# Sixteen cache-to-output copies moved from the prompt stick-breaking stage to the feed-forward stage, on one Trainium2 core

**Profiler page.** One profiled execution on the slowest core, in us unless ns is written; L12 is line 12 of the kernel. 1 busy time (PEld: TensorE's weight loads), 2 busy tenths in 40 slices (PEclk: granted clock), 3 DMA queues, 4 the chain that ended last, 5 costly groups with the idle time before them and its releaser, 6 DMA issues. The chain is left out here.

```text
span 2075.6 us, 31713 instructions
## 1 busy us (share of the span) xinstructions
PE 1897.7 (91%) x11702; PEld 1606.7 (77%) x11702; DVE 995.9 (48%) x1976; ACT 591.1 (28%) x982; POOL 116.0 (6%) x210
## 2 busy tenths in 40 slices
PE   6999999998787767888877999999999999999996
PEld 5777779998454444565647889999999999999995
DVE  5203441000563854555547455465455546545547
ACT  4221001111854752333323133221231122123113
POOL 0000000000101101232200001000000000000000
PEclk9999999999988877999988999999999999999998
DMA  5444448411715706999955514221021022102102
GB/s 213 165 170 165 165 170 318 154 44 54 184 14 174 259 1 225 344 340 353 332 191 189 190 30 139 62 61 31 29 61 40 20 61 61 33 27 61 41 11 104
DMA packets 134911, 274.09 MB, mean 132 GB/s; under 512 B 23625, under 2 KB 76506, under 8 KB 130778
## 3 DMA queue, kind: packets, MB, share of 16 engines
q1 hardware_dynamic: 113434, 154.33, 22.4%
q0 software_dynamic: 21376, 118.38, 16.0%
HBM read 243.24 MB, written 78.97 MB: 155 GB/s over the span
## 5 line engine op out<-in xcount | busy, mean ns | idle before, releaser
L2035 DVE TENSOR_TENSOR tl_x<-tl_x,tl_ps 128x512 f32<-128x512 f32 (+1 forms) x198 | 135.0, 686 | 195.7 <-PE tl_ps L2250 192.8
L497 PE MATMUL tl_ps<-tl_T_lo,tl_up_hi 128*128 128x364 f32 (+1 forms) x1008 | 222.2, 329 | 0.0
L497 PE MATMUL tl_ps<-tl_T_hi,tl_up_lo 128*128 128x364 f32 (+1 forms) x1008 | 222.2, 329 | 0.0
L497 PE MATMUL tl_ps<-tl_T_hi,tl_up_hi 128*128 128x364 f32 (+1 forms) x1008 | 222.2, 329 | 0.0
L497 PEld LDWEIGHTS tl_ps<-tl_T_hi,tl_up_hi 128*128 128x128 f32 x1008 | 174.9, 188 | 1.4
L497 PEld LDWEIGHTS tl_ps<-tl_T_hi,tl_up_lo 128*128 128x128 f32 x1008 | 174.8, 188 | 0.0
L497 PEld LDWEIGHTS tl_ps<-tl_T_lo,tl_up_hi 128*128 128x128 f32 x1008 | 174.7, 188 | 0.0
L466 PE MATMUL fr_ps<-fr_w_hi,h_hi 128*128 128x512 f32 x384 | 153.9, 401 | 0.0
L466 PE MATMUL fr_ps<-fr_w_lo,h_hi 128*128 128x512 f32 x384 | 152.5, 397 | 0.0
L466 PE MATMUL fr_ps<-fr_w_hi,h_lo 128*128 128x512 f32 x384 | 152.5, 397 | 0.0
L2250 PE MATMUL tl_ps<-tl_dn_lo,tl_f_hi 128*128 128x512 f32 x360 | 140.3, 390 | 0.0
(11 more groups left out here) (300 smaller groups left out, 3415.9 us busy)
## 6 DMA issues: line engine op xcount, KB each, us to landing
out_s<-in_cache POOLq DMA_DIRECT2D x8, 4080.0 KB, 20.6
all_lead<-in_w_up SPq DMA_DIRECT2D x44, 512.0 KB, 4.7
fr_raw<-in_w_in POOLq DMA_DIRECT2D x9, 2048.0 KB, 9.3
pg_pages<-in_pool SPq DMA_DIRECT2D x64, 256.0 KB, 4.4
pg_pages<-in_pool POOLq DMA_DIRECT2D x64, 256.0 KB, 4.6
sm_pages<-in_pool POOLq DMA_DIRECT2D x64, 256.0 KB, 4.9
sm_pages<-in_pool SPq DMA_DIRECT2D x64, 256.0 KB, 4.7
zs<-fr_zt SPq DMA_DIRECT2D x48, 256.0 KB, 2.0
```

The costliest lines, as they stand in the source:

```text
L497: last = pe.matmul(out[:, n * 512:n * 512 + b - a], lhs, rhs[:, a:b], start=(i == 0), stop=(i == len(pairs) - 1))
L2035: dve.tensor_tensor(x, x, banks[m % len(banks)][0:n, :], ALU.add).then_inc(added, 1)
```

**Old kernel.**

| | us |
|---|---|
| median of 3 runs | 2077.32 (2076.27 to 2078.36) |
| the profiled execution, its own time | 2077.23 |
| its span in the profile | 2075.6 |
| PE busy | 1897.7 (91%) |
| DVE busy | 995.9 (48%) |
| ACT busy | 591.1 (28%) |
| q1 (hardware_dynamic), share of 16 engines | 22.4% of the span, 154.33 MB |
| q0 (software_dynamic), share of 16 engines | 16.0% of the span, 118.38 MB |

**Reference program.**

```python
def sample_layer(x, kva_bufs, kvb_pool, page_table, conv_buf, lw):
    ...
    for g in range(N_GROUPS):                       # windows 128, 512, 2048
        buf = kva_bufs[g]
        lg = buf.shape[1]
        new_rows = jnp.stack([ka[:, :, g], va[:, :, g]], axis=2)
        full = jnp.concatenate([buf.astype(new_rows.dtype), new_rows], axis=1)
        groups.append((full[:, :, 0], full[:, :, 1], lg + jnp.arange(Sd, dtype=jnp.int32)))
        new_kva.append(full[:, -lg:])
    ...

def conv_ffn(h, conv_buf, w_up, conv_w, conv_b, w_down):
    u = h @ w_up
    u_ext = jnp.concatenate([conv_buf.astype(u.dtype), u], axis=1)
    S = u.shape[1]
    c = conv_b + conv_w[0] * u_ext[:, 0:S]
    for i in range(1, CONV_W):
        c = c + conv_w[i] * u_ext[:, i:i + S]
    a, b = jnp.split(c, 2, axis=-1)
    return (jax.nn.gelu(a) * b) @ w_down, u_ext[:, -(CONV_W - 1):]
```

**Change tried.** The 16 DMAs of `copy_caches` for windows 128 and 512 (8 of 240 KB, 8 of 1008 KB, from one place in device memory to another) are no longer issued in the stick-breaking stage. GpSimd issues them in the tail, after `copy_new_rows` has returned.

```diff
-def tail_stage(nc, K, a, o, zs, gs, early):
+def tail_stage(nc, K, a, o, zs, gs, early, copied):
...
         def _(pool):
             pool.wait_ge(u_ready, 1)
             copy_new_rows(pool, o, zs, rows_copied)
+            copy_caches(pool, a, o, copied, (0, 1))
...
-            prompt_stick_stage(nc, K, G, a, zs, oTd, lambda pool: copy_caches(pool, a, o, copied, (0, 1)))
+            prompt_stick_stage(nc, K, G, a, zs, oTd, lambda pool: None)
             sample_stage(nc, K, G, a, zs, oTd, early)
-        tail_stage(nc, K, a, o, zs, gs, early)
+        tail_stage(nc, K, a, o, zs, gs, early, copied)
```

**Outcome.** The edit cost 0.94% of the run time.

The changed kernel takes 2098.1 us (median; 2095.97 to 2100.92) against 2077.84 us (2076.27 to 2078.95) for the kernel before: ratio 1.0094, 95% interval 1.0078 to 1.0109, so about 20 us slower. The profiled execution took 2095.97 us, its span is 2094.3 us, 18.7 us more than that of before.

A forecast was written before the change was run, and what follows sets the result against it. TensorE, busy without a gap, was taken to bound the feed-forward. 0 us from the stick-breaking stage plus an 18 us stall, less a little, made +16 us: 2093 us, range 2076 to 2108.

The forecast's parts named there:

- Nothing comes back in the stick-breaking stage: Stick-breaking stage: the copies lie on no path, no instruction waits for them, so removing them gives back about 0 us.
- Packet against packet, not byte against byte: Feed-forward DMA queues: one small packet gets in per large copy packet of about 65 KB, as in the front stage.
- Which load is caught, and until when: Feed-forward: up load, and down load behind it, wait for nearly all the copies, which last about 29 us, to about 1329.
- The landing itself: Feed-forward: the down load, issued at 1299.3, lands near 1331 us instead of 1304.
- The path from the late load to TensorE: Feed-forward: ScalarE awaits the down load before emptying PSUM; about 9 us of work follows landing; TensorE stalls about 18 us, once.
- The sum: Whole kernel: 0 from the stick-breaking stage plus 18 us of stall, less a little, gives +16 us.
- less a little: Feed-forward: a small discount from the 18 us stall, for a load that gets through partly, leaving +16 us.
- The way to the other side: Feed-forward: up and down loads finish before the large packets come, nothing waits, 2077 us; within 0.2% was given 0.24.

**Why the prediction was right.**

The main cause: about 10 MB of cache copies, issued by GpSimd at the moment at which SyncE had one load of down weights under way, held that load for 34.5 us instead of 5.5. ScalarE waited for it ahead of the activation that frees the PSUM banks of the up product, and TensorE, which had been busy without a gap, stood still for 18.7 us. The kernel went from 2077.84 to 2098.1 us. Issued after that load had landed, the same copies cost nothing that could be measured (2079.44 us against 2080.02).

1. Nothing comes back in the stick-breaking stage: right. The copies there ended 60 us ahead of the stage's end with no reader. Their removal took the stage's DMA share from 0.50 to 0.27 and left TensorE's busy time in it at 89.78 us in both traces. The kernel that issued the copies at a harmless moment of the feed-forward was level with the kernel before (1.0002, 0.9986 to 1.0019). In the six profiled kernels with the copies moved the up load in question was issued between 1295.6 and 1302.6 us, in the two without at 1297.0 and 1297.6: so the runs show nothing ahead of the feed-forward that got faster.

2. Packet against packet, not byte against byte: right in kind. The prediction took it from one large copy in the front stage, where 21 packets of some 65 KB stood against 20 of 2 KB. In the changed kernel, from 1306 to 1318 us, there are 59 packets of 8 KB or more, nearly all the copies', against 52 of the down load's 4 KB, and SyncE's queue moved 0.22 MB beside 3.69. An estimate from these rows: the copies' queue took 89.7% of 16 engines for these 12 us, so a large packet lasted some 3 us; the down load has 128 rows of 4 KB, eight for each engine, and behind eight large packets they need some 24 us, from 1306 to about 1330. The eight copies of 1008 KB are eight packets for each engine too, so the load ended together with the copies. With these copies in pieces of 252 KB the load landed while they had 3.23 MB still to move. In the table, the coarser the cut of the copies in the same place, the later is the load:

| the copies behind the load | load lands after | TensorE waits |
|---|---|---|
| none (kernel before) | 5.5 us | 0 |
| rows cut in halves of 1 KB (packets of 4 KB) | 10.8 us | 2.7 us |
| 1008 KB copies in pieces of 252 KB | 22.9 us | 7.1 us |
| 1008 KB copies whole | 34.5 us | 18.7 us |

Each row is one profiled execution. The copies of the second row also moved their bytes more slowly (212 GB/s for both queues from 1306 to 1318 us), those of the third at the rate of the fourth (341 against 327 GB/s). The Trainium skill's page "DMA: Bandwidth & Descriptors", section "Queues, rings and completion order", says that each DMA engine goes round the queues that have work and changes over at packet boundaries; the traces agree, 21 packets against 20 and 59 against 52, where the rows are of 2 and 4 KB; of rows of 512 bytes about two got in for each large packet (125 against 64). The same page of the Trainium skill, section "SWDGE vs HWDGE vs iDMA", has 4096 bytes as the preferred ceiling of a packet; the profile counts packets of some 65 KB here (1.37 MB in 21), and the measurement decides.

3. Which load is caught, and until when: right in kind, with a part left out. The prediction let the up load wait for nearly all of the copies and the down load with it. One of the up load's two DMAs was indeed held up, 22.0 us instead of at most 5.0, and the down load behind it 34.5 us. The part left out is that the first eight copies, of 240 KB, come in packets of only 15 KB (from 1300 to 1303 us, 0.86 MB in 56 packets of 8 KB or more). Beside these SyncE's queue moved 1.24 MB of the two loads' 1.57 MB (1297 to 1306 us) before the large packets took over. The late up load was not what TensorE waited for: ScalarE splits the up weights behind the down weights, at 1334.2. With both splits moved to the end of the pair half of the up load landed after 34.2 us.

The landing itself was forecast 31.7 us after the issue of the down load (1331 from 1299.3) and came after 34.5. The copies were to last about 29 us, at 340 GB/s; here their queue moved 3.69 MB in 12 us, 308 GB/s, as the engines were shared.

4. The path from the late load to TensorE: right, and its length was mis-sized. ScalarE took the up product 25 us late (1332.8 instead of about 1307.6) and TensorE resumed at 1338.3. That is 6.5 us after the landing at 1331.8, where about 9 us was forecast. This miss of 2.5 us one way and the landing's 2.8 us the other way nearly cancel, so that the forecast of 18 us for the stall came so close to 18.7 was in part luck. With the split of the down weights moved behind the activations, and the load nearly as late (30.4 us), the profiled execution had a wait of 1.1 us; its median was still 2091.64 us (2080.27 to 2102.78), and the slower executions have no trace. With both splits moved the kernel took 2088.37 us, 10.5 us more than the same order with the copies in the stick-breaking stage (2077.91). The trace shows 4.8 us of wait for the weights themselves and about 2 us of lowered clock; the rest of the difference between the two profiled executions lies ahead of the copies and is not explained. So the order of ScalarE's work is shown to be the path in the profiled executions; that it is the whole cost of the copies at this place is not shown.

5. The sum: 18 us of stall "less a little", so +16; measured +20.3 between the medians. The mis-sized term is that discount. Part of the two loads did get through in time (1.24 of 1.57 MB), but a load has landed only when its last row has, and the stall was 18.7 us. The granted clock after the gap was left out as well. TensorE had stood still for 18.7 us and came back at half speed, by the windows of the changed kernel:

```profile
1338.00:1341.00 3.00, 2.71 (x9) 2.72 (x10) 1.58 (x3) 1.11 (x1) 0.00 (x0) 0.50 0.00 0
1341.00:1345.00 4.00, 4.00 (x23) 4.00 (x22) 3.85 (x6) 1.50 (x2) 0.00 (x0) 0.88 0.00 0
```

A granted clock of 0.50 is the lower of the two levels, 1.2 GHz. 3 us at 0.50 and 4 us at 0.88 lose 1.5 + 0.5 = 2.0 us. With the wait that makes 20.7 us; the feed-forward was 2.0 us ahead in this execution (up load issued at 1295.6, not 1297.6), which gives the 18.7 us between the spans.

6. The way to the other side (the loads finish before the large packets come, 2077 us) did not happen in any of the changed kernel's executions, 2095.97 to 2100.92. With one more wait on GpSimd, which put the copies behind the down load, it did: 2079.44 us.

**What to carry to other kernels.**

A copy that nobody waits for is not free where it meets a load that somebody waits for soon: ask which load is in flight when it starts, how long after its issue that load is needed, and what stands behind it in its reader's order of program. Here one wait on a semaphore, putting the copies behind the critical load, removed the whole loss that could be measured. Cutting the large copies in pieces of a quarter helped, but less surely: a median of 2085.12 us against the kernel before at 2080.02, with executions from 2076.78 to 2100.06. An average DMA share (0.31 from 1270 to 1400 us in the kernel before) says nothing of it, since beside large packets of one queue another moved 0.22 MB where the first moved 3.69.

**What the runs showed of the hardware.**

- The time of a small load beside a bulk copy follows the copy's cut and not only its bytes: 34.5 us for 512 KB beside copies of 1008 KB, and 22.9 us beside the same copies in pieces of 252 KB at the same rate.
- Beside packets of some 65 KB about one row of 4 KB got in for each of them (52 against 59), but about two rows of 512 bytes (125 against 64).
- Cutting rows in halves of 1 KB gave packets of 4 KB (240 for 1.0 MB) and made GpSimd's issues slow: the 8 copies of 1008 KB went out two at a time, some 33 us apart (1323.7, 1357.2, 1391.0, 1425.2), and moved fewer bytes for the same share of the engines (0.98 MB in 6 us at 109.5%, against 2.00 MB at 96.6%).
